# Moving the wait of one spare expert's weight load, and adding four filler matmuls, in a hybrid attention and mixture-of-experts block

## The chip, the core and the metric

The kernel is one launch on one core of a Trainium2 chip. TensorE (PE) does the matmuls and transposes, VectorE (DVE) and ScalarE (ACT) the elementwise work, GpSimd (POOL) the indirect transfers, and SyncE (SP) issues nearly all weight loads. The metric is the device time of one execution in microseconds (us); lower is better. All tensors are float32 in HBM.

## The reference

One layer of a streaming encoder with 512 tokens of width 1024. A first sub-layer mixes tokens (sparse attention beside a recurrent branch). The second, on which this change acts, is a mixture of 32 experts in 4 groups, of which each token uses two:

```python
x = x + gate1 * rms_norm(mix, g_post_mix[l])
h2 = rms_norm(x, g_pre_ffn[l]) * (1 + scale2) + shift2
# hierarchical_moe(h2, ...)
p_groups = softmax(h2 @ w_rg + b_rg); g_idx = argmax(p_groups)
e_val, e_idx = top_k(softmax(e_logits of group g_idx), 2)
for g in range(4):
    gate = einsum('td,edf->tef', h2, w_gate[g])   # d 1024, f 256
    up = einsum('td,edf->tef', h2, w_up[g])
    act = silu(gate) * up * comb[:, g, :, None]
    out = out + einsum('tef,efd->td', act, w_down[g])
x = x + gate2 * rms_norm(out, g_post_ffn[l])
```

## The kernel before, in words

Every engine has its own hand-written program, and semaphores join them. The text here follows the seam between the two sub-layers and the expert loop behind it.

**Routing.** The 512 tokens are four tiles of 128 (NT = 4). When a tile of the residual `x2` is done, its normalised row goes to `h2_dram` (POOL, four stores that count on `h2_stored`), is transposed on PE (`tokens_T`, counting `h2T_done` twice a tile), scaled, and multiplied with the router weights (`router`, L1056, counting `logit_mm` once a tile). Tiles 0 to 2 are routed together, tile 3 alone (EARLY = 3). From the chosen experts PE counts each token's place in its expert's list (`positions`, L1067, bank 0), DVE makes a one-hot mark of the place, and PE builds the table of tokens by expert out of these marks (`to_table`, L1078, bank 7). DVE turns the table into addresses, and POOL then gathers the rows of the first four experts from `h2_dram` into `x_gath` (`gather`, L765, semaphores `gathered[0]` to `gathered[3]`).

**Filler matmuls.** `keep_busy(bank, count)` (L1139) issues `count` float32 matmuls of 128 rows by 512 columns into a bank nobody reads; each shows in the trace as two passes. They wait for nothing. Before the change three stand ahead of the transposes of tile 3 and five behind the routing, just ahead of `rows_T(0)`, the transposes (L1176) of the first gathered rows, which wait for `gathered[0]`.

**Expert loop.** For each expert in turn PE does `gate_up` (L1192, 32 matmuls, counting `gu_done`), the transposes of the next expert's rows, the transposes of the hidden rows (L1200), and `down` (L1211, counting `down_done`). Of 32 experts the weights (3 MB each: gate, up and down of 1 MB) go through a ring of four places. Experts 16 and 17 are apart: they are loaded ahead of the loop into spare places (SPARE = 16). Expert 17's place lies over `rows_u`, the rows that the stores and the transposes of the routing read.

**The queue of SP.** SP runs its list strictly in order: the ring loads of experts 0 to 3, the load of expert 16 (`spare_w[0]`), the gate row, the load of expert 17 (`spare_w[1]`, three transfers, L488 twice and L492), and then the reloads of the ring, each gate and up pair waiting for `gu_done` of the expert that used the place, each down for `down_done`:

```python
def reload(used, e, j):
    sp.wait_ge(gu_done, used + 1)
    load_gate_up(sp, e, ring_w(j), expert_loaded[j])
    sp.wait_ge(down_done, used + 1)
    load_down(sp, e, ring_w(j), slot_loaded[j])
```

Of the kernel before, what the change touches and what calls it, by code (L numbers as in the profile page):

```python
# [31 lines left out]
def hybrid_block(nc, a):  # L32

    _, S, D = a["x"].shape
    NT = S // P
    KD = D // P
# [32 lines left out]
    with ExitStack() as ctx:  # L69
# [3 lines left out]
        def sem(name):  # L73
            return ctx.enter_context(nc.semaphore(name))
# [262 lines left out]
        h2T_done = sem("h2T_done")  # L337
        h2T_out = sem("h2T_out")
        logit_mm = sem("logit_mm")
# [11 lines left out]
        gathered = [sem(f"gathered{j}") for j in range(RING)]  # L351
# [133 lines left out]
        def load_gate_up(eng, e, places, done):  # L485
            for m, w in enumerate((w_gate, w_up)):
                src = w[bass.ds(e, 1)].rearrange("e p k n -> p (e k) n")
                eng.dma_start(places[m].rearrange("p (k n) -> p k n", k=KD), src).then_inc(done, 16)  # L488

        def load_down(eng, e, places, done):  # L490
            src = w_down[bass.ds(e, 1)].rearrange("e p k n -> p (e k) n")
            eng.dma_start(places[2].rearrange("p (k n) -> p k n", k=FC), src).then_inc(done, 16)  # L492

        def load_expert(eng, e, places, done):
            load_gate_up(eng, e, places, done)
            load_down(eng, e, places, done)
# [46 lines left out]
        def _(sp):  # L543
# [80 lines left out]
            def mod_vector(m):  # L624
                return mod_dram[2 * m:2 * m + 2, :].rearrange("r n -> (r n)")
# [24 lines left out]
            load_expert(sp, SPARE, spare_w[0], spare_loaded)  # L650
            sp.wait_ge(x2_ready, NT)
            sp.dma_start(gate_row, mod_vector(GATE2).partition_broadcast(P)).then_inc(rows_loaded, 16)
            sp.wait_ge(h2T_done, 2 * NT)
            sp.wait_ge(h2_stored, 16 * NT)
            load_expert(sp, SPARE + 1, spare_w[1], spare_loaded)

            def reload(used, e, j):
# [170 lines left out]
        def _(pe):  # L828
# [220 lines left out]
            def router(t):  # L1049

                pe.wait_ge(h2T_out, 2 * t + 2)
                if t == 0:
                    pe.wait_ge(router_loaded, 64)
                    pe.wait_ge(attn_out, NT)
                for k in range(KD):
                    last = pe.matmul(ps[6 if t < EARLY else 4][:, NL * t:NL * (t + 1)], h2T[t % 2][:, k, :], w_router[:, k, :],  # L1056
                                     start=(k == 0), stop=(k == KD - 1))
                last.then_inc(logit_mm, 1)

            def positions(tiles, turn):  # L1060

                pe.wait_ge(chosen_ready, turn)
                if turn == 2:
                    pe.wait_ge(slots_ready, 1)
                for t in tiles:
                    for s in range(t + 1):
                        last = pe.matmul(ps[0][:, NE * t:NE * (t + 1)], before[:] if s == t else ones_b[:], chosen[:, s, :],  # L1067
                                         start=(s == 0), stop=(s == t))
                last.then_inc(pos_mm, 1)

            def to_table(tiles, turn):

                pe.wait_ge(slots_ready, turn)
                if turn == 1:
                    pe.wait_ge(mix_raw, 8)
                for t in tiles:
                    for k in range(2):
                        last = pe.matmul(ps[7][:, 0:NE], at_slot[:, t, k, :], token_of[:, t, k, :],  # L1078
                                         start=(t == 0 and k == 0), stop=(t == NT - 1 and k == 1))
                last.then_inc(table_mm, 1)  # L1080
# [55 lines left out]
            def keep_busy(bank, count):  # L1136

                for _ in range(count):
                    pe.matmul(ps[bank][:], ident[:], x2[:, 0, 0:512], start=True, stop=True)  # L1139
# [19 lines left out]
            positions(range(EARLY), 1)  # L1159
            router(3)  # L1160
            to_table(range(EARLY), 1)
            positions((EARLY,), 2)
            to_table((EARLY,), 2)

            for t in range(NT):
                last = pe.matmul(ps[5][:, 0:NE], ones_b[:], chosen[:, t, :], start=(t == 0), stop=(t == NT - 1))
            last.then_inc(pos_mm, 1)
            keep_busy(1, 5)

            def rows_T(e, j, turn):  # L1170
                pe.wait_ge(gathered[j], turn * 16 + 16)
# [7 lines left out]
            def gate_up(e, j, weights, by_halves=False):  # L1179
                (w_g, w_u, _), loaded, count = weights[:3]  # L1180
                if by_halves:
                    pe.wait_ge(first_half_loaded, 32)
                else:
                    pe.wait_ge(loaded, count)
                pe.wait_ge(xgT_out, e + 1)
                if not (isinstance(e, int) and e < 2):
                    pe.wait_ge(hid_ready, e - 1)
                for k in range(KD):
                    if by_halves and k == KD // 2:
                        pe.wait_ge(loaded, count)  # L1190
                    for m in range(2):
                        last = pe.matmul(ps[2 + j % 2][CAP * m:CAP * m + CAP, 0:FE], xgT[:, j % 2, k, :],  # L1192
                                         (w_g, w_u)[m][:, k * FE:(k + 1) * FE], start=(k == 0), stop=(k == KD - 1))
                last.then_inc(gu_done, 1)
# [986 lines left out]
```

## Time and profile before

| | |
|---|---|
| runs | 661.27, 674.57, 665.06 us |
| median | 665.06 us |
| the profiled execution | 661.27 us, span 659.3 us |
| busy share of the span | PE 84%, DVE 52%, POOL 27%, ACT 26% |
| HBM | 162.69 MB read, 12.67 MB written |

The profile is of one execution, and its times count from the start of the span. The granted clock is that of TensorE: 1.00 stands for 2.4 GHz, 0.50 for 1.2 GHz. A DMA share of 1.0 says that the core's 16 DMA engines were all busy. The routing lies between 350 and 376 us, the expert loop between 376 and 627 us, the closing part behind it.

### The profile page before, as it was taken

How to read it: one execution, taken by the hardware profiler on the slowest of the kernel's cores; microseconds unless marked ns; L12 is line 12 of the kernel's file. 1: busy time of each engine (PE TensorE's matmuls, PEld its weight loads, DVE VectorE, ACT ScalarE, POOL GpSimd, SP SyncE). 2: the span in 40 equal slices, each digit the busy share in tenths (PEclk: the TensorE clock that was granted, in tenths of full speed). 3: DMA queues.
4: the chain of work that ended last, by engine and by line, in shares of the span. 5: the costliest groups of instructions: out<-in, count | busy, mean ns of one | idle time of the engine just before them, and what ended most of it. 6: DMA issues, size and time to landing. Idle time of an engine off the chain costs nothing.

```text
span 659.3 us, 9144 instructions
## 1 busy us (share of the span) xinstructions
PE 554.4 (84%) x3239; PEld 369.6 (56%) x3239; DVE 340.9 (52%) x784; ACT 173.9 (26%) x327; POOL 177.5 (27%) x220
## 2 busy tenths in 40 slices
PE   1759999999999966999997699999798999988800
PEld 1338864466666644666886466655465666554500
DVE  3297446468999567765437333333133333423327
ACT  4151134331216666444475100000000000000123
POOL 1061433032506001940010453332222233321100
PEclk9969999999999989899997799999799999999965
DMA  9992300349673605302289669999999999999364
GB/s 362 391 348 50 127 1 0 127 138 346 251 287 128 256 1 193 126 35 55 90 319 425 262 215 368 386 387 380 374 411 398 402 390 393 395 395 403 153 225 166
DMA packets 41044, 167.48 MB, mean 254 GB/s; under 512 B 12132, under 2 KB 12164, under 8 KB 25904
## 3 DMA queue, kind: packets, MB, share of 16 engines
q1 hardware_dynamic: 34880, 156.42, 62.6%
q0 software_dynamic: 5984, 10.57, 4.7%
q8 instruction: 22, 0.36, 0.2%
q14 instruction: 14, 0.11, 0.0%
q10 hardware_dynamic: 144, 0.00, 0.0%
HBM read 162.69 MB, written 12.67 MB: 266 GB/s over the span
## 4 chain that ended last, share of the span: by engine, by line
PE 67%; DMA 15%; DVE 9%; issue 4%; ACT 2%; SPq 2%; POOLq 0%; DVEq 0%; POOL 0%; ACTq 0%
PE ps L1192 14%; DMA region_w<-in_w_up_dram 9%; PE ps L1211 7%; PE ps L1111 7%; PE ps L952 6%; PE ps L915 5%; PE ps L905 4%; PE ps L909 4%; PE ps L1176 4%; DMA region_x<-in_g_pre_mix_dram 3%; PE ps L888 3%; PE ps L840 2%; PE ps L1200 2%; PE ps L1035 1%; PE ps L1007 1%
## 5 line engine op out<-in xcount | busy, mean ns | idle before, releaser
L1192 PE MATMUL ps<-region_w,region_y 128*64 128x256 f32 x736 | 88.5, 394 | 7.7 <-DMA region_w<-in_w_up_dram 5.8
L1192 PEld LDWEIGHTS ps<-region_w,region_y 128*64 128x64 f32 x736 | 63.0, 142 | 39.2 <-issue 14.6
L458 POOL TENSOR_TENSOR split_w<-region_w,split_w 128x512 fp32r<-128x512 f32 x40 | 52.3, 1339 | 113.4 <-ACT split_w L445 113.4
L1551 ACT ACTIVATE region_y<-ps 64x256 f32<-64x256 f32 x32 | 12.1, 377 | 245.6 <-PE ps L1192 245.6
L2071 DVE TENSOR_TENSOR region_y<-region_y,ps 64x256 f32<-64x256 f32 x32 | 13.5, 423 | 118.1 <-ACT region_y L1551 118.1
L777 POOL DMA_INDIRECT y_dram<-region_y,small x32 | 32.2, 1006 | 146.7 <-DVE region_y L2092 145.8
L1211 PE MATMUL ps<-region_w 128*64 128x512 f32 x176 | 42.6, 601 | 9.5 <-issue 8.2
L905 PE MATMUL ps<-split_w 128*128 128x512 f32 x128 | 35.3, 420 | 5.6 <-ACT split_w L1295 5.6
L915 PE MATMUL ps<-split_w 128*128 128x512 f32 x128 | 37.0, 418 | 2.5 <-DVE split_w L455 2.5
L765 POOL DMA_INDIRECT region_t<-h_dram,small x32 | 31.4, 981 | 28.1 <-POOL small L762 28.1
L1176 PEld LDWEIGHTS ps<-ident,region_t 64*128 64x128 f32 x256 | 30.6, 200 | 14.1 <-issue 14.1
L952 PE MATMUL ps<-split_w 128*128 128x512 f32 x128 | 35.5, 423 | 3.6 <-DVE region_h L1798 3.6
L1176 PE MATMUL ps<-ident,region_t 64*128 64x64 f32 x256 | 35.0, 277 | 1.4 <-DMA region_t<-h_dram,small 1.4
L2092 DVE COPY region_y<-ps 128x512 f32<-128x512 f32 x32 | 22.1, 691 | 26.1 <-PE ps L1211 26.1
L909 PE MATMUL ps<-split_w,split_h 128*128 128x512 f32 x128 | 35.2, 407 | 0.0
L915 PEld LDWEIGHTS ps<-split_w 128*128 128x128 f32 x128 | 24.3, 196 | 15.5 <-issue 8.2
L905 PEld LDWEIGHTS ps<-split_w 128*128 128x128 f32 x128 | 23.9, 197 | 16.2 <-issue 10.0
L952 PEld LDWEIGHTS ps<-split_w 128*128 128x128 f32 x128 | 24.7, 199 | 13.7 <-issue 7.6
L1192 PE MATMUL ps<-region_qk,region_y 128*64 128x256 f32 x256 | 29.2, 379 | 2.4 <-DMA region_qk<-in_w_up_dram 2.4
L909 PEld LDWEIGHTS ps<-split_w,split_h 128*128 128x128 f32 x128 | 24.2, 195 | 9.7 <-issue 4.9
L1192 PEld LDWEIGHTS ps<-region_qk,region_y 128*64 128x64 f32 x256 | 22.0, 137 | 11.6 <-issue 5.8
L445 ACT ACTIVATE split_w<-region_w 128x2048 fp32r<-128x2048 f32 (+1 forms) x18 | 23.4, 1333 | 14.7 <-DMA region_w<-in_w_in_dram 14.7
(274 smaller groups left out, 950.1 us busy)
## 6 DMA issues: line engine op xcount, KB each, us to landing
region_w<-in_w_gate_dram SPq DMA_DIRECT2D x23, 1024.0 KB, 18.0
region_w<-in_w_up_dram SPq DMA_DIRECT2D x23, 1024.0 KB, 23.7
region_w<-in_w_down_dram SPq DMA_DIRECT2D x22, 1024.0 KB, 24.9
region_w<-in_w_ada_dram SPq DMA_DIRECT2D x16, 1024.0 KB, 5.7
region_w<-in_w_ada_dram SPq DMA_DIRECT2D x4, 2048.0 KB, 17.4
region_w<-in_w_in_dram SPq DMA_DIRECT2D x4, 2048.0 KB, 13.2
region_v<-in_w_down_dram SPq DMA_DIRECT2D x8, 1024.0 KB, 21.3
region_qk<-in_w_gate_dram SPq DMA_DIRECT2D x7, 1024.0 KB, 17.1
```

The source lines that it names most:

```text
L445: act.activation(halves(w)[0][:, k, :], raw(w)[:, k, :], ACT.Copy).then_inc(hi_ready, 1)
L458: eng.tensor_tensor(lo[:, row, :], raw(w)[:, row, :], hi[:, row, :], ALU.subtract).then_inc(pchain, 1)
L765: pool.indirect_dma_start(out=x_gath[:, j, :], out_offset=None, in_=h2_dram, in_offset=bass.IndirectOffsetOnAxis(ap=gidx[0:CAP, j:j + 1], ...
L777: pool.indirect_dma_start(out=y_dram, out_offset=bass.IndirectOffsetOnAxis(ap=sidx[:, j:j + 1], axis=0), in_=y_out[:, j, :], in_offset=Non ...
L905: pe.matmul(ps[u % 2][:], h_hi[:, k, rows], w_hi[:, k, :], start=(k == 0), stop=False)
L909: pe.matmul(ps[u % 2][:], h_lo[:, k, rows], w_hi[:, k, :], start=False, stop=False)
L915: last = pe.matmul(ps[u % 2][:], h_hi[:, k, rows], w_lo[:, k, :], start=False, stop=(k == KD - 1))
L952: last = pe.matmul(ps[bank][:], left[:, k, c * P:(c + 1) * P], right[:, k, :], start=(m == 0 and k == 0), stop=(m == 2 and k == KD - 1))
L1111: last = pe.matmul(ps[bank][:], left, right, start=(first and m == 0), stop=(last_part and m == KD - 1))
L1176: last = pe.transpose(ps[j % 2][:, k * CAP:(k + 1) * CAP], x_gath[:, j, k:D:KD], ident[0:CAP, 0:CAP])
L1192: last = pe.matmul(ps[2 + j % 2][CAP * m:CAP * m + CAP, 0:FE], xgT[:, j % 2, k, :], (w_g, w_u)[m][:, k * FE:(k + 1) * FE], start=(k == 0), ...
L1211: last = pe.matmul(ps[6 + j % 2][CAP * n:CAP * n + CAP, :], hidT[:, j % 2, k, :], w_d[:, k * D + 512 * n:k * D + 512 * (n + 1)], start=(k ...
```

## The change

Two edits. On SP the load of expert 17 waits no longer for the transposes of all four tiles but for the router's matmuls of all four, for the four stores as before, and for the arrival of the first gather. On PE two of the filler matmuls are issued between the table of tiles 0 to 2 and the positions of tile 3, and the five at the end of the routing become seven.

```diff
             sp.dma_start(gate_row, mod_vector(GATE2).partition_broadcast(P)).then_inc(rows_loaded, 16)
-            sp.wait_ge(h2T_done, 2 * NT)
+            sp.wait_ge(logit_mm, NT)
             sp.wait_ge(h2_stored, 16 * NT)
+            sp.wait_ge(gathered[0], 16)
             load_expert(sp, SPARE + 1, spare_w[1], spare_loaded)
...
             positions(range(EARLY), 1)
             router(3)
             to_table(range(EARLY), 1)
+            keep_busy(1, 2)
             positions((EARLY,), 2)
             to_table((EARLY,), 2)
...
             last.then_inc(pos_mm, 1)
-            keep_busy(1, 5)
+            keep_busy(1, 7)
```

PE's program at the end of the routing, before the change. `region_y` holds the one-hot marks, `before` and `ones_b` are constants of the position count, `region_x,ident` is the filler.

```order
L1078 MATMUL ps<-region_y 128x32 [waits mix_raw,slots_ready]
L1078 MATMUL ps<-region_y 128x32 x5
L1067 MATMUL ps<-region_m,ones_b 128x32 [waits slots_ready,chosen_ready]
L1067 MATMUL ps<-region_m,ones_b 128x32 x2
L1067 MATMUL ps<-region_m,before 128x32
L1078 MATMUL ps<-region_y 128x32 [waits slots_ready]
L1078 MATMUL ps<-region_y 128x32
L1166 MATMUL ps<-region_m,ones_b 128x32 x4
L1139 MATMUL ps<-region_x,ident 128x512 x5
L1176 MATMUL ps<-ident,region_t 128x64 [waits gathered0]
```

The same place of PE's program after the change; line numbers are one or two higher there.

```order
L1079 MATMUL ps<-region_y 128x32 [waits mix_raw,slots_ready]
L1079 MATMUL ps<-region_y 128x32 x5
L1140 MATMUL ps<-region_x,ident 128x512 x2
L1068 MATMUL ps<-region_m,ones_b 128x32 [waits slots_ready,chosen_ready]
L1068 MATMUL ps<-region_m,ones_b 128x32 x2
L1068 MATMUL ps<-region_m,before 128x32
L1079 MATMUL ps<-region_y 128x32 [waits slots_ready]
L1079 MATMUL ps<-region_y 128x32
L1168 MATMUL ps<-region_m,ones_b 128x32 x4
L1140 MATMUL ps<-region_x,ident 128x512 x7
L1178 MATMUL ps<-ident,region_t 128x64 [waits gathered0]
```

Two fillers now stand between the table of the early tiles and the positions of the last one, and seven instead of five ahead of the first gathered rows. Each row of a filler is two passes in the trace.

SP's list around the load of expert 17 (the three rows of `region_h`), before the change:

```order
L652 DMA region_w<-mod_dram 128x1024 [waits x2_ready]
L488 DMA region_h<-in_w_gate_dram 128x2048 [waits h2_stored,h2T_done]
L488 DMA region_h<-in_w_up_dram 128x2048
L492 DMA region_h<-in_w_down_dram 128x2048
L664 UNCONDITIONAL_BRANCH
L664 ISA
L488 ISA [waits gu_done]
```

And after it:

```order
L652 DMA region_w<-mod_dram 128x1024 [waits x2_ready]
L488 DMA region_h<-in_w_gate_dram 128x2048 [waits gathered0,h2_stored,logit_mm]
L488 DMA region_h<-in_w_up_dram 128x2048
L492 DMA region_h<-in_w_down_dram 128x2048
L665 UNCONDITIONAL_BRANCH
L665 ISA
L488 ISA [waits gu_done]
```

The order of the list is the same; only the semaphores ahead of the three transfers differ, and the ring's reloads stay behind them.

## Rows read from the trace of the kernel before

**Rows 1.** Chain that ended last, in order of time: start, duration, what.

```profile
369.35 6.12 DMA region_t<-h_dram,small
...
465.26 31.82 DMA region_w<-in_w_up_dram
...
582.28 29.92 DMA region_w<-in_w_up_dram
```

**Rows 2.** Stretches of 10 us: engines' busy time, PEclk, DMA share, GB/s.

```profile
390.00:400.00 10.00, 9.27 (x70) 6.33 (x66) 3.25 (x7) 0.76 (x2) 4.65 (x8) 1.00 1.01 381
...
600.00:610.00 10.00, 8.64 (x62) 5.33 (x60) 3.46 (x8) 0.76 (x2) 1.20 (x2) 1.00 0.99 410
```

**Rows 3.** SP's issues in order of time: start, duration, line, transfer.

```profile
364.08 0.34 SPq L488 DMA_DIRECT2D region_h<-in_w_gate_dram  x1
...
364.93 0.43 SPq L492 DMA_DIRECT2D region_h<-in_w_down_dram  x1
...
383.89 0.36 SPq L488 DMA_DIRECT2D region_w<-in_w_gate_dram  x1
```

**Rows 4.** DMA issues, 364.7 to 365.5 and 383 to 384: KB, us to landing.

```profile
region_h<-in_w_down_dram SPq DMA_DIRECT2D x1, 1024.0 KB, 9.7
...
region_w<-in_w_gate_dram SPq DMA_DIRECT2D x1, 1024.0 KB, 6.1
```

**Rows 5.** Landings of the gathers issued at 375.46 and at 391.96.

```profile
DMA to landing us min/median/max: 3.0/3.0/3.0
...
DMA to landing us min/median/max: 7.9/7.9/7.9
```

**Rows 6.** DMA queue of POOL, 372 to 373 and 373 to 374: packets, MB, share.

```profile
q0 software_dynamic: 1, 0.00, 1.0%
...
q0 software_dynamic: 79, 0.19, 79.7%
```

**Rows 7.** PE in order of time: start, duration, line, what, count, [idle before].

```profile
361.59 2.75 PE L1078 MATMUL ps<-region_y 128*128 128x32 f32 x12
...
364.91 0.26 PE L1067 MATMUL ps<-region_m,ones_b 128*128 128x32 bf16 x3 [0.57 <-DVE region_m L2004]
...
366.55 1.06 PE L1078 MATMUL ps<-region_y 128*128 128x32 f32 x4 [1.35 <-DVE small L2023]
...
367.56 6.63 PE L1139 MATMUL ps<-region_x,ident 128*128 128x512 f32 x10
...
375.60 1.07 PE L1176 MATMUL ps<-ident,region_t 64*128 64x64 f32 x8 [1.42 <-DMA region_t<-h_dram,small]
...
378.34 5.36 PE L1192 MATMUL ps<-region_w,region_y 128*64 128x256 f32 x32 [1.67 <-DVE region_y L2080]
```

**Rows 8.** Weight loads of four fillers, in order of time.

```profile
370.26 0.34 PEld L1139 LDWEIGHTS ps<-region_x,ident 128*128 128x128 f32 x1 [0.52 <-issue]
...
371.11 0.34 PEld L1139 LDWEIGHTS ps<-region_x,ident 128*128 128x128 f32 x1 [0.52 <-issue]
...
372.74 0.19 PEld L1139 LDWEIGHTS ps<-region_x,ident 128*128 128x128 f32 x1 [0.24 <-issue]
373.16 0.19 PEld L1139 LDWEIGHTS ps<-region_x,ident 128*128 128x128 f32 x1 [0.24 <-issue]
```

**Rows 9.** Half microseconds in which the clock stood or changed (PEclk third from last).

```profile
364.00:364.50 0.50, 0.34 (x2) 0.20 (x1) 0.47 (x5) 0.31 (x3) 0.00 (x0) 0.50 0.86 352
...
371.50:372.00 0.50, 0.50 (x2) 0.12 (x1) 0.00 (x0) 0.00 (x0) 0.50 (x1) 0.72 1.16 492
...
378.50:379.00 0.50, 0.50 (x5) 0.33 (x4) 0.00 (x0) 0.00 (x0) 0.50 (x1) 0.60 0.01 0
```

**Rows 10.** Two later `gate_up`, each behind a wait for its weights.

```profile
472.29 6.27 PE L1192 MATMUL ps<-region_w,region_y 128*64 128x256 f32 x32 [3.74 <-DMA region_w<-in_w_up_dram]
...
588.10 3.67 PE L1192 MATMUL ps<-region_qk,region_y 128*64 128x256 f32 x32 [2.36 <-DMA region_qk<-in_w_up_dram]
```

**Rows 11.** First reader of expert 17's weights, stretch 500 to 520.

```profile
L1192 PE MATMUL ps<-region_h,region_y x32: 379/379/379, 512.0 to 515.3; 128*64 128x256 f32 x32
```

## The prediction

> **What bounds the kernel now.** I read the chain that ended last first. Through the expert loop it alternates between PE's matmuls and two waits for ring weights that were issued some 30 us before they landed, 31.82 us from 465.26 and 29.92 us from 582.28 [rows 1]. A load that takes 30 us to land stands in a queue. The table of stretches says how long that queue has been there: from 390 to 610 all 22 stretches of 10 us have a DMA share between 0.99 and 1.03 [rows 2]. So from about 390 us on the transfers are the bound: 26 experts' weights and the rows have to go through, without a pause, and what PE gains inside that stretch is waited away at the next weights. The end of the run moves only as far as the start of this unbroken stream moves.
>
> The stream starts with the first reload of the ring. SP issues it at 383.89 [rows 3], 0.19 us behind the end of the first `gate_up` (378.34 + 5.36 = 383.70) [rows 7]. Its first MB lands 6.1 us later, at 390.0 [rows 4]. So the question is what decides 383.70 and 390.0. Backwards from there: `gate_up` follows the transposes of the first gathered rows (375.60) after 2.74 us; the transposes follow the landing of the first gather, issued at 369.35 and landed 6.12 us later, at 375.47 [rows 1, 7]; the gather follows the table, which follows the positions of tile 3 at 364.91 [rows 7].
>
> Two things on this path are slow. The load of expert 17 was issued from 364.08 and its last MB, issued at 364.93, landed 9.7 us later, at 374.63 [rows 3, 4]; the first gather was issued into it. POOL's queue moved one packet in the microsecond from 372 and 79 in the next [rows 6], that is, nothing while the load ran. A gather that found the engines empty landed in 3.0 us [rows 5]. And TensorE runs at 1.2 GHz at 364 us, comes back to 2.4 in the half microsecond from 371.5, some 4 us into the fillers, and falls again around 378.5 [rows 9], after two gaps without matmuls: 374.19 to 375.60 and 376.67 to 378.34 [rows 7]. Thus the first `gate_up` takes 5.36 us where one at 2.4 GHz takes 3.67 [rows 7, 10].
>
> **Step 1: the two fillers ahead of the positions.** They add four passes behind the table of the early tiles, which ends at 361.59 + 2.75 = 364.34. A pass takes 0.85 us at 1.2 GHz (370.26 to 371.11) and 0.42 at 2.4 (372.74 to 373.16) [rows 8]. At 364 the clock is 0.50 [rows 9], so I take 3.4 us: they end at 367.74, where the positions of tile 3 started at 364.91, as soon as DVE had chosen [rows 7]. Nothing hides these 2.8 us, since the positions, the marks on DVE, the table and the addresses all stand in one line behind. The other end is 4 x 0.42 = 1.7, an end at 366.04 and a delay of 1.1. I take the slow end because the row shows the clock, less 0.2 for a table of tile 3 that may meet the clock on its way back: 2.6. The gather is then issued at 369.35 + 2.6 = 371.95.
>
> **Step 2: the gather without the load.** SP now holds the load of expert 17 until the gather has landed. Behind that wait stand the load's three transfers and the ring's reloads, of which the first cannot go before 382 anyway. Expert 17's weights are read first at 512.0 [rows 11], some 126 us after the new load should have landed: that delay costs nothing. The first gather meets empty engines, as the one at 375.46 did: 3.0 us instead of 6.12, landing at 374.95 instead of 375.47. Its bounds are these 3.0 and the 7.9 of a gather within the full stream [rows 5].
>
> The Trainium skill, on the page "DMA: Bandwidth & Descriptors", section "Queues, rings and completion order", says that each DMA engine takes turns between the queues that it has work for, a packet at a time. By that rule the first gather was not held by the load at all, and taking the load away would give back next to nothing. The one packet and then 79 speak against it here; what it would do is the last rival below.
>
> **Step 3: the fillers behind the routing.** They start at 367.56 + 2.6 = 370.16, now 14 passes for 10. At 2.4 GHz they take 14 x 0.42 = 5.9 us and end at 376.1. With 1.2 GHz for as long as before (367.56 to 371.75, 4.2 us, 4.9 passes), they take 4.2 + 9.1 x 0.42 = 8.0 and end at 378.2. I take the fast end: four passes of the same kind now run from 364.34, and the clock came back 4 us after the fillers began before. They have no wait, but the transposes stand behind them, so these start at 376.1, not with the gather at 374.95: 0.5 later than before.
>
> **Step 4: the first `gate_up`.** It starts 2.74 us behind that, at 378.84. Of the two gaps ahead of it the first is now filled; 1.7 us remain. A `gate_up` behind a wait of 2.36 us ran at full speed (3.67 us), one behind 3.74 us at half (6.27) [rows 10]. Mine is nearer to the first: 3.67, ending at 382.5 against 383.70, 1.2 earlier. If the clock falls all the same it is 5.36 and 384.2, 0.5 later.
>
> **Step 5: the stream.** Expert 17's load goes out at 374.95 + 0.1. Before, it took from 364.08 to 374.63, 10.55 us; 0.5 more for gathers that now share the time (0.19 MB in the row that I have, at 381 GB/s) [rows 2, 6]. It lands at 386.1, and the first MB of the reload behind it needs 1.05 MB / 381 GB/s = 2.75: 388.9. From PE's side: 382.5 + 0.19 + 6.1 = 388.8. The two agree, against 390.0 before. The gathers of experts 1 to 3 go out at about 374 to 378 into the load, and with up to 7.9 us land by 386; the second expert's rows are needed at about 382.5, and its gather, issued ahead of the load, needs about 3. The hole that the DMA engines had behind 374.63 is filled, but an equal hole opens ahead, from 364 on, so no transfer time is won but this shift.
>
> The sum: 1.1 us off 661.27, the profiled execution's time, gives 660.2. That execution was the fastest of the three; the median is 3.8 above it, so I forecast 665.06 - 1.1 = **664.0**.
>
> **Rivals.** *Cold all the way (slower).* The two early fillers at 1.2 GHz hold the routing by 2.8 us, and do not bring the clock back because the positions, the marks and the table behind them leave PE nearly idle (1.35 us before the table of tile 3 [rows 7]). Then the 14 passes start at 370.4 and take 8.0: 378.4. The transposes are 2.8 late, and if the clock falls again, `gate_up` ends at 386.5, 2.8 late; the stream starts as much later: 661.27 + 2.8 = 664.1, as a median 667.9. It decides from the point where the clock at the start of the seven fillers is still 0.50. For it: the table matmuls up to 364.34 did not bring the clock back [rows 7, 9]. Against it: the fillers did, some 4 us after their start.
>
> *Warm already.* In an execution where the clock stands at 2.4 GHz at 364 the delay is 1.1, the gather lands at 373.45, the fillers run from 368.66 to 374.6, the transposes start 1.0 earlier and `gate_up` ends at 381.0, 2.7 earlier. The load lets the reload through in time: 373.55 + 11.05 = 384.6, and the reload's MB lands at 387.3, 2.7 earlier as well. 658.6, as a median 662.4. Against it: the row at 364.
>
> *The gather is slow for another reason.* The load does not hold it, and it takes its 6.12 us from 371.95: 378.07. PE is without matmuls for longer than before, the clock falls, `gate_up` ends at 386.2, and expert 17's load from 378.2 runs past it: 2.5 later, 663.8, as a median 667.6. Against it stands POOL's queue [rows 6].
>
> **How the numbers follow.** The forecast 0.45, cold all the way 0.27, warm already 0.15, the slow gather 0.08, anything else 0.05. All four lie within 3 us, while the three runs of before span 13.3 us; about 2% (13 us) is what a measurement of this kernel can tell from no change. The range goes from 662.4 and 667.9, the ends of the cases, outwards: down to 658.5, where the fast case meets a median as low as the lowest run (661.27 - 2.7 = 658.6), and up to 670, half of the way to a median that falls on the high run. Faster by over 2%: 0.03, within: 0.94, slower: 0.03. The small tails are the scatter of the runs, no mechanism.
>
> **What would show it.** In the changed kernel's trace: four passes of the filler ending near 367.7, and positions of tile 3 right behind them (step 1); the first gather landing 3 us after its issue, at about 375, and expert 17's load issued at its landing (step 2); 14 passes at 0.42 us, ending near 376 (step 3); a first `gate_up` of 3.7 us that ends near 382.5 (step 4); a first reload issued by 383 whose first MB lands near 389, and a DMA share of 1.0 from there to 610 (step 5). The prediction is wrong if the early fillers take 1.7 us, if the seven run at half speed, or if the loop's stream has idle stretches, so that its start does not set the end.

## The result and the profile after

The changed kernel is slower, by less than 2% but resolved. Its median is 670.99 us against 665.05 (18 runs of each); the ratio is 1.0092, with a 95% interval of 1.0064 to 1.0120. I had forecast 664.0, in a range of 658.5 to 670.0. The sign was wrong, and the time lies outside the range. Some executions run longer at a lower granted clock: the medians are of all executions, and the ratios leave the longer ones out. The profiled execution took 669.67 us (span 667.9) where the one of before took 661.27.

**Where to compare from.** Two executions of one kernel already differ in the part that nothing here touches. So I cut both at the first transfer that SP issues behind the last matmul of the first sub-layer (L1111 before, L1112 after). In before's order of SP:

```profile
344.69 0.33 SPq L488 DMA_DIRECT2D region_w<-in_w_gate_dram  x1
```

and in after's:

```profile
347.32 0.33 SPq L488 DMA_DIRECT2D region_w<-in_w_gate_dram  x1
```

Up to this cut after is 2.63 us late. Nothing of the change acts there, and second profiles of the two unchanged kernels (below) reach the cut 1.6 us sooner and 7.6 us later than the first, so I take it for scatter. From the cut to the end it takes 669.67 − 347.32 = 322.35 us where before took 661.27 − 344.69 = 316.58. This tail of the run is 5.8 us longer, about as much as the medians differ (5.9), and has to be explained. Below, "aligned" is a time of after less 2.63, or a time of another profile less what its cut is later than before's.

**The routing and the first `gate_up`.** PE in order of time, columns as in [rows 7]:

```profile
361.12 1.98 PE L1057 MATMUL ps<-region_m,region_t 128*128 128x36 f32 x16 [1.35 <-DVEq L1910]
363.53 2.77 PE L1079 MATMUL ps<-region_y 128*128 128x32 f32 x12 [0.43 <-DVE small L2025]
366.11 3.76 PE L1140 MATMUL ps<-region_x,ident 128*128 128x512 f32 x4
...
369.66 0.29 PE L1068 MATMUL ps<-region_m,ones_b 128*128 128x32 bf16 x3
...
371.32 0.63 PE L1079 MATMUL ps<-region_y 128*128 128x32 f32 x4 [1.34 <-DVE small L2025]
371.89 6.25 PE L1140 MATMUL ps<-region_x,ident 128*128 128x512 f32 x14
...
378.08 1.09 PE L1178 MATMUL ps<-ident,region_t 64*128 64x64 f32 x8
...
380.84 3.67 PE L1194 MATMUL ps<-region_w,region_y 128*64 128x256 f32 x32 [1.67 <-DVE region_y L2082]
```

The four early passes stand ahead of the positions, the 14 late ones have no gap behind them, and the first `gate_up` takes 3.67 us for 5.36. It ends at 384.51, aligned 381.88, against 383.70 before. Two half microseconds, one within the early fillers and one behind them, the clock third from last, as in [rows 9]:

```profile
367.00:367.50 0.50, 0.50 (x2) 0.34 (x1) 0.00 (x0) 0.44 (x1) 0.00 (x0) 0.50 0.21 82
...
370.00:370.50 0.50, 0.00 (x0) 0.00 (x0) 0.45 (x3) 0.00 (x0) 0.00 (x0) 0.98 0.00 0
```

The early fillers run at 1.2 GHz, and 4 us after their start the clock is at 2.4. POOL's first gather, and then its landing:

```profile
373.69 1.01 POOL L766 DMA_INDIRECT region_t<-h_dram,small  x1 [0.96 <-POOL small L763]
```

```profile
DMA to landing us min/median/max: 3.6/3.6/3.6
```

It landed in 3.6 us instead of 6.12. SP's order shows what is released by it, and when the first reload goes out, as in [rows 3]:

```profile
377.43 0.34 SPq L488 DMA_DIRECT2D region_h<-in_w_gate_dram  x1
...
378.29 0.43 SPq L492 DMA_DIRECT2D region_h<-in_w_down_dram  x1
...
384.71 0.36 SPq L488 DMA_DIRECT2D region_w<-in_w_gate_dram  x1
```

The first reload is issued at 384.71, aligned 382.08: 1.8 us **earlier** than before. Up to here the change does what it says, and in this profile a little more than I forecast. A part of that is luck: in the other five profiles below that have both edits the first reload goes out at an aligned 383.4, 0.5 us earlier than before, and a second profile of before has it at 385.4.

**The stream.** Stretches of 10 us, columns as in [rows 2] (the last three: clock, DMA share, GB/s):

```profile
380.00:390.00 10.00, 8.68 (x68) 6.15 (x70) 3.38 (x6) 0.38 (x1) 7.65 (x8) 1.00 1.07 345
390.00:400.00 10.00, 9.52 (x76) 6.66 (x72) 3.08 (x6) 0.76 (x2) 5.96 (x10) 1.00 1.05 195
...
600.00:610.00 10.00, 8.22 (x60) 5.10 (x60) 3.11 (x6) 0.76 (x2) 1.21 (x2) 1.00 1.01 400
```

From 390 to 400 the DMA engines are as busy as ever and move 195 GB/s, where before they moved 381 in the same stretch [rows 2]. Read the share alone and nothing is wrong; the loss stands in the column beside it. The third part of expert 17's load, issued at 378.29, needs 15.7 us where it took 9.7 [rows 4]:

```profile
region_h<-in_w_down_dram SPq DMA_DIRECT2D x1, 1024.0 KB, 15.7
```

The DMA queues in two microseconds of it, 388 to 390 (packets, MB, share of the 16 engines' time; q1 is SP's, q0 POOL's; a packet counts with all its time where it starts, so a share can pass 100%), in after:

```profile
q1 hardware_dynamic: 52, 0.39, 126.4%
q0 software_dynamic: 23, 0.00, 0.8%
```

and in before, where the reloads run in the same two microseconds:

```profile
q1 hardware_dynamic: 116, 0.82, 97.0%
```

A packet of SP's queue takes 2 x 16 x 1.264 / 52 = 0.78 us on average instead of 2 x 16 x 0.97 / 116 = 0.27. A few packets of 4 bytes are among them, 5 and 16; the weight packets alone, of 8 KB, take 0.86 us instead of 0.31. POOL's 23 packets beside them carry next to no bytes and hardly any time of their own. Twelve of the 23 have 32 bytes. These belong to the eight indirect writes of the token table (`table_dram`, one number of 4 bytes to each of 128 places): POOL's queue has 128 such packets in every profile with all eight of these writes, 64 with half of them, and none without. The tensor's view, in after:

```profile
L796 POOL DMA_INDIRECT table_dram<-small x8: 963/971/1020, 381.1 to 390.1; - x8
...
DMA to landing us min/median/max: 5.8/9.8/11.5
```

and in before:

```profile
L795 POOL DMA_INDIRECT table_dram<-small x8: 963/967/1015, 376.7 to 385.7; - x8
...
DMA to landing us min/median/max: 3.5/4.7/7.8
```

It is not that each of these packets slows whatever runs beside it. In before ten of them lie in the same two microseconds, and in after 53 pass from 396 to 398.5 among weight packets of 0.32 us. The slow stretches stand behind: from 388 to 396, when 38 had passed, and from 398.5 to 401 the weight packets take 0.97 and 0.87 us, with 29 and 8 of the small ones inside. By what path the writes hold up what follows them, no run here shows.

Before, six of the eight were issued ahead of the first reload: between the landing of expert 17's load (374.63) and the first reload (383.89 [rows 3]) the engines stood nearly empty. That is the hole that the prediction filled with the load.

**What becomes of it.** The lost bytes are not made up. The chain of after waits four times for ring weights where [rows 1] shows two such waits, and first at 407.07:

```profile
407.07 26.51 DMA region_w<-in_w_up_dram
...
438.90 32.57 DMA region_w<-in_w_up_dram
...
475.97 30.67 DMA region_w<-in_w_up_dram
...
591.43 29.39 DMA region_w<-in_w_up_dram
```

Expert 17's first matmul is at 521.6, aligned 519.0, where before had 512.0 [rows 11]:

```profile
L1194 PE MATMUL ps<-region_h,region_y x32: 379/379/379, 521.6 to 524.8; 128*64 128x256 f32 x32
```

If I add up the bytes in stretches of 2 us from 4.7 us ahead of the cut to 217 us behind it, after has moved 2.25 MB less than before. At 400 GB/s that is 5.6 us, of the 5.8 that its tail is longer.

### The profile page after: what moved, and what is told of

The parts are those of the page before. It is cut to its first block, busy times and chain, and to the rows that moved or that the text cites. A ratio compares the mean times of both kernels' runs of the same rounds, so it can differ in the third digit from the quotient of the medians.

```text
span 667.9 us, 9160 instructions
## 1 busy us (share of the span) xinstructions
PE 552.3 (83%) x3247; PEld 364.8 (55%) x3247; DVE 337.1 (50%) x784; ACT 174.1 (26%) x327; POOL 181.1 (27%) x220
## 3 DMA queue, kind: packets, MB, share of 16 engines
q0 software_dynamic: 5984, 10.57, 4.8%
## 4 chain that ended last, share of the span: by engine, by line
PE 61%; DMA 23%; DVE 8%; issue 3%; ACT 3%; POOL 2%; SPq 1%; POOLq 0%; DVEq 0%; ACTq 0%
DMA region_w<-in_w_up_dram 18%; PE ps L1194 11%; PE ps L1112 7%; PE ps L953 6%; PE ps L916 5%; PE ps L1213 5%; PE ps L906 4%; PE ps L910 4%; DMA region_w<-in_w_ada_dram 4%; PE ps L889 3%; PE ps L841 3%; PE ps L1178 2%; POOL split_w L455 2%; PE ps L1140 1%; PE ps L1036 1%
## 5 line engine op out<-in xcount | busy, mean ns | idle before, releaser
L1194 PE MATMUL ps<-region_w,region_y 128*64 128x256 f32 x736 | 85.9, 386 | 14.8 <-DMA region_w<-in_w_up_dram 13.1
L1194 PEld LDWEIGHTS ps<-region_w,region_y 128*64 128x64 f32 x736 | 61.1, 139 | 46.1 <-issue 24.3
L841 PE MATMUL ps<-region_w,region_c 128*32 128x512 f32 x192 | 25.6, 639 | 4.0 <-DMA region_w<-in_w_ada_dram 4.0
## 6 DMA issues: line engine op xcount, KB each, us to landing
region_w<-in_w_in_dram SPq DMA_DIRECT2D x4, 2048.0 KB, 12.4
```

What stands on the lines that cost most here:

```text
L841: last = pe.matmul(ps[bank][32 * r:32 * r + 32, :], c_rep[:, k, :], w[:, 512 * r:512 * (r + 1)], start=(k == 0), stop=(k == KD - 1))
```

## The experiments

The theory from this comparison: the table's small writes slow the stream of weights that they run in, and the change moved expert 17's load into them. The rivals: the added fillers cost it by themselves; the reloads and expert 17's load get into each other's way without the writes; and the delay depends on the place in the program, not on the writes.

The table below reads every profile from its own cut, as above. "MB" is what the stream had moved less than before's (−) or more (+) by 217 us behind the cut; the ratio is to runs of before that were taken beside it. The two single profiles of before lie 1.4 us apart in the tail, those of after 1.7, so a smaller difference between two profiles tells nothing.

| kernel | profiled | cut | tail | MB | ratio (95%) |
|---|---|---|---|---|---|
| before | 661.27 | 344.69 | 316.58 | 0 | |
| before, again | 661.10 | 343.13 | 317.97 | −0.39 | |
| after | 669.67 | 347.32 | 322.35 | −2.25 | 1.0092 (1.0064 to 1.0120) |
| after, again | 678.95 | 354.88 | 324.07 | −2.12 | |
| load alone | 666.59 | 346.89 | 319.70 | −0.85 | 1.0040 (1.0002 to 1.0077) |
| fillers alone | 667.25 | 346.90 | 320.35 | −1.50 | 1.0034 (.9989 to 1.0079) |
| after, no table | 666.29 | 350.43 | 315.86 | +0.26 | .9955 (.9914 to .9996) |
| before, no table | 664.26 | 350.48 | 313.78 | +1.25 | 1.0002 (.9943 to 1.0061) |
| before, table if needed | 672.47 | 355.35 | not used | | 1.0009 (.9949 to 1.0069) |
| after, table if needed | 663.82 | 346.97 | 316.85 | −0.07 | 1.0008 (.9946 to 1.0069) |
| before, table later | 669.08 | 346.66 | 322.42 | −2.03 | 1.0196 (1.0058 to 1.0333) |
| load alone, table if needed | 663.87 | 350.27 | 313.60 | +1.31 | 1.0006 (.9952 to 1.0060) |
| after, 512-byte writes | 667.27 | 349.45 | 317.82 | +0.18 | .9970 (.9924 to 1.0016) |
| after, half of the writes | 664.74 | 344.64 | 320.10 | −1.24 | 1.0038 (.9994 to 1.0082) |

Of before with the table if needed only the ratio is used.

**The load alone: SP's new waits without the fillers.**

```diff
-            sp.wait_ge(h2T_done, 2 * NT)
+            sp.wait_ge(logit_mm, NT)
             sp.wait_ge(h2_stored, 16 * NT)
+            sp.wait_ge(gathered[0], 16)
```

> Only the wait of expert 17's load is moved; the fillers are as before. Theory A (the eight table writes of POOL now meet the load and slow the weight packets): the gather is issued at about 369.4 as before, lands 3 us later, the load runs from about 372.5 to 383, and the table writes go out between 376.7 and 386 as before, straight into it. Weight packets take about three times their usual time while these writes are under way, and the kernel loses most of what the changed kernel lost: 3 to 6 us over the kernel before, ratio 1.004 to 1.009. Theory B (the fillers hold up the routing, and that is the loss): without them the load's move costs nothing and may give 1 to 2 us: ratio 0.997 to 1.000.

```profile
380.00:390.00 10.00, 9.53 (x76) 6.63 (x72) 3.01 (x6) 0.76 (x2) 7.28 (x9) 1.00 1.07 230
```

230 GB/s at a share of 1.07, in the stretch in which its table writes are issued (377.6 to 387.4). Its tail is 3.1 us longer than before's: the moved load makes a part of the loss, without any filler. It loses although its first reload goes out at an aligned 379.9, 4 us ahead of before's. Against the same kernel without the writes (below, 313.60) its tail is 6.1 us longer.

**The fillers alone.**

```diff
             to_table(range(EARLY), 1)
+            keep_busy(1, 2)
...
-            keep_busy(1, 5)
+            keep_busy(1, 7)
```

> Only the fillers are added (two ahead of the positions of tile 3, seven for five behind the routing); expert 17's load waits as before. Theory A (table writes against the load): expert 17's load is over before the table writes begin; only the last of them meet the first reload, as before. The routing is held by 1 to 3 us and the first matmuls of the loop run at 2.4 GHz, 1.7 us faster: -1 to +2 us, ratio 0.998 to 1.003. Theory B (the fillers are the loss): +4 to +6 us, ratio 1.006 to 1.009.

```profile
390.00:400.00 10.00, 9.52 (x75) 6.40 (x72) 3.51 (x7) 0.38 (x1) 5.92 (x10) 1.00 0.90 280
```

I had this one too low: the tail is 3.8 us longer than before's, 2.4 longer than that of before's second profile. The fillers hold the routing and with it the table's writes, issued here from 382.1 to 391.3, and the first reload goes out at 387.2 (aligned 385.0, 1.1 us later than before's) into them. So the fillers cost something by themselves; 280 GB/s in that stretch suggest that a part of it comes through the writes, but the fillers alone without the writes were not run.

**After and before without the table's writes.** POOL's loop and SP's wait for it are left out, of either kernel:

```diff
-            for n in range(2 * NT):
-                pool.indirect_dma_start(out=table_dram, out_offset=bass.IndirectOffsetOnAxis(ap=slot_i[:, n:n + 1], axis=0),
-                                        in_=token_v[:, n:n + 1], in_offset=None).then_inc(table_set, 16)
...
-            sp.wait_ge(table_set, 16 * 2 * NT)
```

> The changed kernel without POOL's eight writes of the table and the wait for them; left out is the table that only the rounds for overfull experts would read. Theory A: the weight stream runs at its usual 400 GB/s from the start of expert 17's load on; the 5.5 us that the stream lost come back and POOL has some 10 us fewer to issue, so that the shift that was forecast shows: 1 to 3 us under the kernel before, ratio 0.995 to 0.999. Theory B, or any cause outside the table writes: still 4 to 6 us over the kernel before, ratio 1.006 to 1.009.

> The kernel before without POOL's eight writes of the table and the wait for them; left out is the same table. Theory A: the writes ran while the DMA engines had nothing else, and only the last of them met the first reload (16 weight packets took 93% of the engines for 2 us): 0 to 3 us under the kernel before, ratio 0.995 to 1.000. If the writes cost the same wherever they stand, by their work on the engines or by POOL's issue time, this kernel gains as much as the changed one does without them, some 6 us: ratio 0.991.

This is the experiment that decides. Without the writes the changed kernel's tail is 315.86 us, 6.5 less than with them, and it is no longer slower (.9955). The unchanged kernel gains as well, 2.8 us in its one profile; its ratio (1.0002) does not show it. Its stretch from 390 to 400, its first `gate_up`, and the landing of its first reload:

```profile
390.00:400.00 10.00, 9.53 (x68) 6.11 (x70) 4.51 (x8) 0.38 (x1) 2.40 (x4) 1.00 1.00 399
...
384.39 3.67 PE L1188 MATMUL ps<-region_w,region_y 128*64 128x256 f32 x32 [1.67 <-DVE region_y L2076]
...
region_w<-in_w_gate_dram SPq DMA_DIRECT2D x1, 1024.0 KB, 4.8
```

So before paid a little already: its last writes ran into its first reload, whose first MB took 6.1 us to land instead of 4.8. From 385 to 387 its engines were busy for 0.68 of the time and moved 57 GB/s. But only about half of the 2.8 us is the writes'. In this profile the first `gate_up` ran at 2.4 GHz (3.67 us for 5.36) without any edit to the fillers, and the first reload went out at an aligned 382.46, 1.4 us earlier than before's 383.89.

Of the 5.8 us, then, 6.5 − 2.8 = 3.7 are the writes' at the least, and 6.5 − 1.4 = 5.1 with those 1.4 us of earlier start left out. The rest is the difference of these two kernels' single profiles, near what two profiles of one kernel differ by, and their ratios lean the other way (.9955 and 1.0002).

**The writes only if an expert's list is overfull.** The table is read in that case alone, and these inputs have none. POOL reads the largest count and branches; SP's wait for the writes moves into the rounds that read the table:

```diff
+            pool.wait_ge(count_ready, 1)
+            most_pool = pool.value_load(most_tokens[0:1, 0:1], min_val=0, max_val=S)
+            with pool.If(most_pool > CAP):
-            for n in range(2 * NT):
+                for n in range(2 * NT):
```

> The kernel before, with POOL's eight table writes inside a branch that is taken only when an expert holds more tokens than fit one round; everything is still computed. Theory A (table writes slow the weight packets while both run): the first reload starts without the writes in its way, as in the kernel before without the table, less some 2 us of POOL's time for reading the count and the branch, which is off the path: 2 to 3 us under the kernel before from the end of the mix on, ratio 0.994 to 0.998. Rival C (it was not the writes but the absence of POOL's issues or of the wait that helped): no gain, 0.998 to 1.002, since the branch puts an instruction with its own waits there.

> The changed kernel, with the eight table writes inside the same branch. Theory A: as the changed kernel without the table, 0 to 3 us under the kernel before, ratio 0.995 to 1.000, against 1.009 for the changed kernel. Rival C: it stays near 1.009.

```profile
390.00:400.00 10.00, 9.52 (x76) 6.50 (x72) 2.76 (x6) 0.38 (x1) 3.62 (x6) 1.00 1.01 390
```

After with the branch moves 390 GB/s where after moved 195; its tail is 5.5 us shorter than after's and its ratio is 1.0008. The computation is whole here, so the loss against before goes when the writes go, not when work is left out. The ratio alone would not show it, since its interval (.9946 to 1.0069) still touches after's (from 1.0064); and before with the branch, at 1.0009, shows neither a gain nor that there is none. The branch itself shows no cost that these runs resolve: the tail is 1.0 us longer than with the loop left out.

**Before with the writes at another place**, behind POOL's first turn in the expert loop:

```diff
-            for n in range(2 * NT):
...
             pool.wait_ge(gath_idx, 2)
             pool_turn(0)
+            for n in range(2 * NT):
```

> The kernel before, with the same eight table writes issued after POOL's first turn of the loop (at about 415 us) and not ahead of it; expert 17's load and the fillers are as before. Theory A: the first reload starts free of the writes (3 us earlier than before), but all eight now meet the full stream and cost it about 2.2 MB, 5.5 us, as in the changed kernel: +2 to +4 us over the kernel before from the end of the mix on, ratio 1.003 to 1.007, with a stretch of 10 us near 415 to 425 in which the stream moves 150 to 250 GB/s at a DMA share of about 1. Rival D (what slows the stream is its start, the place where load and reload follow each other, and not the writes): no such stretch at 415, ratio 0.993 to 0.998.

The writes are now issued from 414.4 to 423.3, into the deep stream of a kernel with none of the change's edits:

```profile
410.00:420.00 10.00, 9.47 (x72) 6.19 (x70) 4.09 (x8) 0.38 (x1) 5.41 (x6) 1.00 1.02 397
420.00:430.00 10.00, 9.57 (x77) 6.62 (x74) 2.69 (x5) 0.73 (x2) 6.42 (x10) 1.00 1.01 194
```

194 GB/s, with a share of 1.01 and a clock of 1.00, as in after at 390. The loss is 2.03 MB and 5.8 us of tail, more than the 2 to 4 us expected: the first reload did not go out earlier for it (aligned 383.84). The price follows the writes, and the place sets only whether there is a stream to pay it.

**The load alone, with the conditional table.** SP's edit of the load alone, and POOL's branch (of which one line is shown):

```diff
-            sp.wait_ge(h2T_done, 2 * NT)
+            sp.wait_ge(logit_mm, NT)
             sp.wait_ge(h2_stored, 16 * NT)
+            sp.wait_ge(gathered[0], 16)
...
+            with pool.If(most_pool > CAP):
```

> The moved load without the fillers, with the table writes inside the branch. Theory A, with the steps of the prediction that held: the first gather lands 3 us earlier, expert 17's load runs at 400 GB/s behind it, and the reload follows without a hole: 2 to 3 us better than the kernel before with the branch, 4 to 6 us under the kernel before from the end of the mix on, ratio 0.990 to 0.995. If moving the load has a cost of its own beside the writes: no better than the kernel before with the branch, 0.995 or above.

```profile
380.00:390.00 10.00, 7.85 (x59) 5.62 (x60) 3.39 (x6) 0.38 (x1) 2.92 (x6) 1.00 0.98 350
390.00:400.00 10.00, 9.53 (x76) 6.68 (x74) 3.38 (x6) 0.38 (x1) 3.17 (x5) 1.00 1.02 401
...
382.80 3.67 PE L1196 MATMUL ps<-region_w,region_y 128*64 128x256 f32 x32 [1.67 <-DVE region_y L2084]
```

The shortest tail of all: 313.60 us, and +1.31 MB, the same as before without the table (313.78, +1.25). So in this pair, with the writes gone, moving the load brings nothing; the filled hole ahead and the hole it opens cancel, as the prediction had it. The pair does not show what the move is worth where the clock falls, since before without the table happened to run its first `gate_up` at 2.4 GHz too. I had expected a ratio of .990 to .995; 1.0006 (from .9952) excludes that.

**After with writes of 512 bytes.** The same eight transfers to the same number of places, but each writes a row of `ident`, 128 float32, into a tensor of its own (the table is left out):

```diff
+    wide_dram = nc.dram_tensor("wide_dram", [S * NE, P], F32).ap()
...
-                pool.indirect_dma_start(out=table_dram, out_offset=bass.IndirectOffsetOnAxis(ap=slot_i[:, n:n + 1], axis=0),
-                                        in_=token_v[:, n:n + 1], in_offset=None).then_inc(table_set, 16)
+                pool.indirect_dma_start(out=wide_dram, out_offset=bass.IndirectOffsetOnAxis(ap=slot_i[:, n:n + 1], axis=0),
+                                        in_=ident[:, :], in_offset=None).then_inc(table_set, 16)
```

> The changed kernel with POOL's eight table writes sent, to the same 128 places each, as rows of 512 bytes into another DRAM tensor instead of 4 bytes; left out is the table that only the rounds for overfull experts would read. If the small size of the writes slows the weight packets, the loss shrinks to the bytes that the writes move (8 x 128 x 512 bytes = 0.5 MB, 1.3 us) plus what they disturb: 0 to +2 us against the kernel before from the end of the mix on, and no stretch at a third of the rate. If it is their number, or any scattered write to DRAM, the deficit of the stream stays at 2 MB or more and the kernel near +5 us or above.

The stretch, and the view of the tensor:

```profile
390.00:400.00 10.00, 9.53 (x68) 6.07 (x69) 4.43 (x8) 0.38 (x1) 6.42 (x10) 1.00 1.02 417
```

```profile
L797 POOL DMA_INDIRECT wide_dram<-ident,small x8: 963/970/1016, 384.5 to 393.5; - x8
...
DMA to landing us min/median/max: 5.7/6.2/6.5
```

128 times the bytes cost far less: the stream moves 417 GB/s, the writes land sooner (6.2 us for 9.8) and the loss is gone (+0.18 MB). The tail is 2.0 us longer than after's without any writes (315.86), little more than two profiles of one kernel differ by. So it is not the count of POOL's packets (5,984 over the span of either profile), nor their issue, nor the indirect form. Several things changed together, the size of a write, the least distance between places (512 bytes for 4) and the tensors read and written, and the run does not part them. The Trainium skill, on the page "DMA: Bandwidth & Descriptors", section "Specifications", gives 512 bytes as the least transfer for full rate and says that below it the DMA engine reads, changes and writes back. This run agrees with the figure at its two ends, 4 and 512 bytes; that reading and writing back is the mechanism, no run here shows.

**After with half of the writes.** Four of the eight transfers are left out, and SP waits for four:

```diff
-            for n in range(2 * NT):
+            for n in range(NT):
```

> The changed kernel with four of the eight table writes; left out is half of the table that only the rounds for overfull experts would read. If each write that meets the stream costs about the same, the deficit of the stream is half of 2.3 MB, about 1.2 MB, and the stretch from the end of the mix to the end lies near +2.5 us against the kernel before, between the changed kernel (+5.8) and the one without the table (-0.7). If the writes only disturb when the load and the reload meet, it is either all or nothing.

```profile
385.00:390.00 5.00, 4.94 (x38) 3.34 (x40) 1.90 (x3) 0.00 (x0) 2.84 (x4) 1.00 1.12 226
390.00:395.00 5.00, 4.52 (x32) 2.73 (x29) 2.66 (x5) 0.38 (x1) 1.18 (x2) 1.00 0.89 246
```

The loss is 1.24 MB of after's 2.25: about half, for half of the writes, and not all or nothing. On average a transfer of 128 places costs the stream some 0.3 MB, or 0.7 us. It is no fixed price: in before 31 packets of the last writes passed from 389 to 391.5 among weight packets of 0.31 us, and from 392 to 393.5 these took 0.40, not 0.9.

**Both kernels once more**, unchanged, for the scatter of one profile.

> The kernel before once more, for the scatter of its stretches: from SP's first load behind the last mix matmul to the end 316.6 us were seen; within 1 us of that if the differences of 3 to 6 us that were read from single profiles are real. The stretch ahead of it (344.7 us) may differ by some us, as between the profiles of the experiments.

> The changed kernel once more: from the same point to the end 322.4 us were seen; within 1 us of that, with the slow stretch of the stream while the table writes run, if the loss is theirs.

Both tails missed what was expected, within 1 us of the first: they are 1.4 and 1.7 us longer. Before's stretch from 390 to 400 again:

```profile
390.00:400.00 10.00, 9.26 (x70) 6.33 (x66) 3.25 (x7) 0.76 (x2) 3.92 (x8) 1.00 1.02 380
```

and after's, whose cut is 7.6 us later than in its first profile:

```profile
390.00:400.00 10.00, 9.52 (x78) 6.79 (x76) 2.69 (x5) 0.38 (x1) 7.87 (x9) 1.00 1.11 322
400.00:410.00 10.00, 9.00 (x70) 6.14 (x66) 3.56 (x8) 0.76 (x2) 5.57 (x10) 1.00 0.90 242
```

The slow stretch is there again, behind writes issued from 390.0 to 399.0, and again 2.1 MB are missing. Its time of 678.95 against 669.67 is mostly the front (7.6 of 9.3 us).

## Why the prediction was wrong

**Step 1 held.** The four passes took 3.57 us at 1.2 GHz, from the table's end at 366.30 (3.4 forecast). The positions came at 369.66, aligned 367.0: 2.1 later than before, not 2.8, since the router ahead of them had run at 2.4 GHz here (1.98 us for 3.63). The gather was issued at an aligned 371.06, forecast 371.95.

**Step 2 held.** The gather alone landed in 3.6 us (3.0 forecast), and the load went out behind it. The Trainium skill, on the page "DMA: Bandwidth & Descriptors", section "Queues, rings and completion order", says that an engine takes turns between queues packet by packet. By that, as I took it, the first gather would have gained next to nothing when the load was taken away; it gained 2.5 us, and before, its queue had moved one packet from 372 to 373, beside the load, and 79 in the next microsecond [rows 6], so the measurement decides against it for this gather. Within the full stream a gather landed in 7.9 us [rows 5] beside loads that took 30 [rows 1], so there it did not wait for what was issued ahead of it, and the rule fits better.

**Steps 3 and 4 held.** The 14 passes took 6.10 us from 372.05 (5.9), all at 2.4 GHz; the transposes began at an aligned 375.45 (376.1); `gate_up` took 3.67 us and ended at an aligned 381.88 (382.5, before 383.70). "Cold all the way" and "the gather is slow for another reason" did not happen. The end of `gate_up` lies between the forecast (1.2 earlier than before) and "warm already" (2.7 earlier): 1.8 earlier. In the other five profiles with both edits it is `gate_up` of 3.67 us as well, but the first reload only 0.5 earlier, so the mechanism held and the size lies within the scatter.

**Step 5 failed**, and with it the sum. It says of expert 17's load: "Before, it took from 364.08 to 374.63, 10.55 us; 0.5 more for gathers that now share the time". The load took from 377.43 to 378.29 + 15.7 = 393.99, 16.6 us, against 11.05 forecast; the 5.5 us between them have two parts. After without the table and after with the branch took 13.2 and 13.4 us for the same load, so 3.1 to 3.4 us are the writes', and the rest of their price fell on the reloads behind. The other 2.2 to 2.4 us stay without the writes: they are the term for what else shares the engines, which I had put at 0.5. And the first MB of the reload landed at 384.71 + 12.4 = 397.1, aligned 394.5, forecast 388.9. Without the table it landed at an aligned 391.6, later than before's 390.0, and yet that stream was 0.26 MB ahead: with the load and the reload joined, the landing of that MB is no longer the start of the stream, as I had taken it to be.

```profile
region_h<-in_w_down_dram SPq DMA_DIRECT2D x1, 1024.0 KB, 12.4
...
region_w<-in_w_gate_dram SPq DMA_DIRECT2D x1, 1024.0 KB, 8.2
```

Those are the load's third part and the first reload in after without the table, issued at 382.50 and 389.14.

I counted the gathers that the load would meet and left out the eight table writes that POOL issues right behind them: the sum had no term for them. "The hole that the DMA engines had behind 374.63 is filled" was true, but the hole was not free: the writes ran in it, and in it there was next to nothing that they could slow. Moving 3 MB into it made them slow the load, and everything behind the load waits in the same queue.

None of the rivals named this. The one that came nearest in size, the slow gather at 667.6, had another mechanism. The range, 658.5 to 670.0, was built from where the start of the stream can move; it had no term for the speed of the stream, which I took as 381 GB/s throughout.

What remained of the forecast gain can be seen only without the writes: after's tail is then 0.7 us shorter than before's in its first profile, 2.1 than in its second, where 1.1 was forecast. But against before without the writes it is 2.1 us longer. By the single profiles that would be the fillers (315.86 with them, 313.60 for the moved load without them). With both edits the first reload goes out at an aligned 383.4, for the moved load alone at 381.1 without the writes and 379.9 with them; and in both of these the first `gate_up` took 3.67 us with the five old fillers. So there the moved load by itself was enough for the fast `gate_up`, and the early fillers only held the routing. The ratios (1.0006 and 1.0008 with the branch) do not show that difference, and what it is worth stays open.

## What to carry to other kernels

Before a transfer is moved into a stretch where the DMA engines are idle, list every transfer in that stretch with the size of its pieces, not its bytes: 1,024 writes of 4 bytes, 4 KB in all, cost a stream of 400 GB/s 2.3 MB, and next to nothing where it stood still. Read the DMA share and the GB/s together, because a share of 1.05 with half of the usual rate is contention that the share hides. Scattered writes of a few bytes belong where nothing else moves, or behind a test of whether anybody will read them, or in longer rows (512 bytes were enough here).

## What the runs showed of the hardware

Small writes slowed packets that were not their own: weight packets of 8 KB took 0.86 us instead of 0.31 from 388 to 390, and POOL's packets accounted for 0.8% of the engines' time there. The slow stretches came behind the writes' packets more than beside them. It showed in three places (after at 390, before at 420, the load alone at 380), and not with writes of 512 bytes to places at least 512 bytes apart.

The clock came back in the changed kernel although DVE, the positions and the table stood between the two groups of fillers: it read 0.98 in the half microsecond from 370.0 with PE idle in it, and all 14 late passes ran at 2.4 GHz.
